# Seven multiplications for eight in 92 instead of 38 weight slabs, all weight sums on GpSimd, and a fifth ring place that is lent

## The chip, the cores and the metric

The kernel runs on one core of a Trainium2 chip. The metric is the device time of one execution in microseconds (us). Three runs of the kernel before took 3034.43, 3034.98 and 3039.52 us, median 3034.98. On this kernel a difference below about 0.2% (6 us) can't be told from none.

## The reference, cut to what matters

Two models run one after the other on 256 tokens of width 1024. The first has two layers over two streams, the latent one (in the code s = 0) and the context (s = 1). The part that matters is its gated feed-forward, of which there are seven: both streams before and after the mixer in layer 0, and in layer 1 both before, and the latent one alone after it.

```python
D_MODEL = 1024
D_FF = 2816
def _swiglu(h, w1, w3, w2):
    return (jax.nn.silu(h @ w1) * (h @ w3)) @ w2
...
        lat = lat + 0.5 * ml[2] * _swiglu(_modulate(lat, norm_ffn1_g[l], ml[0], ml[1]), *ffn1)
        cx = cx + 0.5 * mc[2] * _swiglu(_modulate(cx, norm_ffn1_g[l], mc[0], mc[1]), *ffn1)
...
        lat = lat + 0.5 * ml[8] * _swiglu(_modulate(lat, norm_ffn2_g[l], ml[6], ml[7]), *ffn2)
        if not last:
            cx = cx + 0.5 * mc[8] * _swiglu(_modulate(cx, norm_ffn2_g[l], mc[6], mc[7]), *ffn2)
```

`_modulation` makes nine vectors for each layer from a weight matrix of 1024 x 9216 (the ada weights). The second model has an attention block and a mixture of 32 experts (MoE). All is float32.

## The kernel before, in words

**Slabs.** All dense layers read their weights as slabs of 1 MB, 1024 inputs by 256 outputs. `first_order` writes one list of stages, the plan, and each engine walks it in that order and picks its own part of each stage. A feed-forward (l, s, j) has 11 pairs of a gate and an up slab, then 12 down slabs. SyncE (SP) loads slab after slab into a ring of RING = 4 places, each as soon as the slab that is 4 back has been multiplied. A plain gate or up slab is 16 products of 128x128 by 128x256, with two PE records each (32), and fills one PSUM bank. Four banks go round.

**Halved slabs.** In 38 slabs, the pairs 1 to 10 of (1,0,0) and 2 to 10 of (1,0,1), the slab is cut into four quarters (input half x output half) and the activations into four (token half x input half), and seven quarter products with sums take the place of eight (Winograd's form of Strassen's scheme). A quarter product is 4 products of 128x128 by 128x128, so such a slab has 56 PE records (L1214) and takes two of the four banks. It needs:
- `halves`, once for a feed-forward: four VectorE (DVE) subtractions or additions of 128x512 on the activations;
- `combine`, for each slab: four subtractions of 128x512 on the weights, on GpSimd (POOL, L2597 to L2603). They can begin when the slab is loaded and when the halved slab two before it is done, since their results lie in two buffers. PE waits for them after three of its seven products;
- sums of the products out of PSUM. ScalarE (ACT) copies one product (L1600), then DVE makes four sums, and after an up slab one product of 128x512 of gate and up. ACT's Silu of a gate follows DVE's sums.

**What else rides along.** The ada weights come in two ways. As `ada` stages they are slabs that PE multiplies in 1 us. As `vada` stages, 28 in (0,1,0) and 12 in (0,0,1), one to a slab, DVE multiplies a 1 MB slab by the condition vector in four instructions of 128x1024 (L1901; for every fourth slab the first two are L1898). PE sums them up (`vsum`) and turns them (`turn`), when ACT has copied them. SP's load of a `vada` slab waits until the one four before it has been used, and the ring loads behind it in SP's queue wait too. The other passenger is the recurrence of the mixer: in (0,0,0), (0,1,1) and (1,1,0), for each of four heads, DVE makes decays (`decay`, twice 4.5 us), ACT takes their exponentials (L1676), POOL multiplies keys into them (`times`, L2612 and L2614), and PE takes scores (`score`, L1305 and L1322). `rope` is a chain of DVE steps in (0,1,0), the last of them L1895 x<-x,h. `norm` needs `sum` (one bank, freed by DVE in `inv`), DVE and ACT.

The MoE part at the end loads its weights in pieces of 4 MB.

Of the kernel before, what the change touches and what calls it, by code (L numbers as in the profile page):

```python
# [12 lines left out]
P = 128  # L13
# [13 lines left out]
RING = 4  # L27
AHEAD = 3
# [22 lines left out]
HALVED = {(1, 0, 0): range(1, 11), (1, 0, 1): range(2, 11)}  # L51
ON_POOL = ((1, 0, 0), (1, 0, 1))
# [5 lines left out]


def on_pool(stage):  # L60

    return stage[1:4] in ON_POOL

# [146 lines left out]
def with_halves(plan):  # L210
# [3 lines left out]
    for run in HALVED:  # L214
        l, s, j = run
        mine = [i for i, n in enumerate(slabs) if is_halved(plan[n]) and plan[n][1:4] == run]
        ready = max(n for n in range(slabs[mine[0]]) if plan[n] == ("norm", l, s, 2 * j))
        busy = [n for n in range(slabs[mine[0]]) if plan[n][0] == "gmlp"]
# [4 lines left out]
    return [one for more, stage in zip(before, plan) for one in (*more, stage)]  # L223

# [106 lines left out]
class Counts:  # L331


    def __init__(self, plan):
# [5 lines left out]
        self.halved, self.halved_slab, self.last_halved, self.halves_at, self.combined, self.sums_at, self.halved_gates = (  # L340
            {}, [], {}, {}, {}, {}, set())
        self.combines = {"d": 0, "p": 0}
        for n, stage in enumerate(plan):
# [19 lines left out]
            if kind == "combine":  # L363
                engine = "p" if on_pool(stage[1:]) else "d"
                self.combines[engine] += 1
                self.combined[stage[1:]] = (engine, self.combines[engine])
# [106 lines left out]
def build(nc, a, out):  # L473
    with ExitStack() as ctx:
# [9 lines left out]
        ring = sb("ring", [P, AHEAD + RING + 1, SLAB])  # L484
# [28 lines left out]
        def part(*shape):  # L513
# [282 lines left out]

        def mixed_of(stage, nth):

            m = mixed[nth % 2]
            return m[:, :, 0, :], m[:, :, 1, :], mixed4[stage[1:4] == (1, 1, 0)][nth % 2]  # L800
# [35 lines left out]
        def _(sp):  # L836
            def first():
                for n, stage in enumerate(plan):
# [38 lines left out]
                    if k >= RING:  # L877
                        sp.wait_ge(fb_slab, k - RING + 1)
                    sp.dma_start(ring[:, ring_place(k), 0:width], src).then_inc(w_full[k % RING], 16)
# [13 lines left out]
            for g in range(2, MOE_SLABS // QUAD):  # L893
                if g == 3:
                    sp.wait_ge(fb_slab, at.slabs - RING + 1)
# [207 lines left out]
        def _(pe):  # L1103
# [23 lines left out]
            def first():  # L1127
# [3 lines left out]
                for n, stage in enumerate(plan):  # L1131
# [9 lines left out]
                    def weights():  # L1141

                        k = at.slab[n]
                        pe.wait_ge(w_full[k % RING], 16 * (k // RING + 1))
# [51 lines left out]
                    elif is_halved(stage):  # L1196
                        g = at.group[n]
                        bx = fresh()
                        if g >= 3:
# [8 lines left out]
                        (a11, a12), (a21, a22) = [[hs[stage[2]][:, 4 * k:4 * k + 4, t * P:t * P + P] for k in range(2)]  # L1208
                                                  for t in range(2)]
# [12 lines left out]
                        engine, made = at.combined[stage]  # L1222
                        pe.wait_ge(combined_p if engine == "p" else combined_d, made)
# [1528 lines left out]
```

## Time and profile before

| | us |
|---|---|
| median of 3 runs | 3034.98 |
| profiled execution, its own time | 3039.78 |
| its span | 3038.0 |
| PE busy | 2864.5 (94%) |
| DVE busy | 987.1 (32%) |
| POOL busy | 318.5 (10%) |

A row of the timeline or of the chain of waits gives a start, a duration and what ran; x32 is 32 records, one plain slab. The window view gives busy microseconds of every engine in a stretch. What stands in brackets at the end of a row is how long the engine was idle before it and what released it. The profiled execution was 4.8 us slower than the median; differences are worked out inside the profile and put onto the median.

### The profile page before, as it was taken

The page shows a single profiled execution, that of the slowest core. Times are in us where ns is not written, and L with a number is a line of the kernel's source. Part 1 is how long each engine was busy: PE and PEld are TensorE (multiplying, and loading weights), DVE is VectorE, ACT ScalarE, POOL GpSimd, SP SyncE. Part 2 cuts the span into 40 slices and gives each one's busy share as a digit, 9 for nine tenths or more (in the row PEclk, how much of TensorE's full clock was granted, in tenths as well). Part 3 has the DMA queues.
Part 4 walks back from the last instruction along what each step waited for, and adds up shares of the span by engine and source line. Part 5 has one row for each costly group of instructions (what it writes and reads, how often), then busy time and mean ns, then how long its engine had stood idle before and what let it go on. Part 6 is the DMA issues. An engine that isn't in the chain of part 4 may idle for free.

```text
span 3038.0 us, 38593 instructions
## 1 busy us (share of the span) xinstructions
PE 2864.5 (94%) x16882; PEld 2420.1 (80%) x16882; DVE 987.1 (32%) x1846; ACT 550.3 (18%) x822; POOL 318.5 (10%) x344
## 2 busy tenths in 40 slices
PE   8999999999999999999999999999999999866666
PEld 6888888888888788889888888889988888533432
DVE  3764034331433315333014433523146412210111
ACT  2101222123211101010023206210012340200000
POOL 0000011100121000058001210028100000000000
PEclk9999999999999999999999999999999999988887
DMA  9774443344334566464444344364433228899998
GB/s 402 270 273 171 153 146 133 128 144 153 138 138 131 202 235 230 173 236 166 154 153 153 135 142 153 127 234 168 153 126 136 99 104 339 368 430 430 430 432 361
DMA packets 74139, 641.40 MB, mean 211 GB/s; under 512 B 8304, under 2 KB 9584, under 8 KB 21232
## 3 DMA queue, kind: packets, MB, share of 16 engines
q1 hardware_dynamic: 71376, 631.55, 54.9%
q10 hardware_dynamic: 2592, 7.33, 0.6%
q8 instruction: 136, 2.23, 0.3%
q14 instruction: 35, 0.29, 0.0%
HBM read 637.80 MB, written 1.05 MB: 210 GB/s over the span
## 4 chain that ended last, share of the span: by engine, by line
PE 85%; DMA 13%; DVE 1%; issue 0%; ACT 0%; SPq 0%; DVEq 0%; ACTq 0%
PE ps L1236 34%; PE ps L1258 18%; DMA ring<-in_w_moe 12%; PE ps L1214 8%; PE ps L1433 7%; PE ps L1246 3%; PE ps L1269 3%; PE ps L1463 2%; PE ps L1034 2%; PE ps L1322 1%; DMA ring<-in_w_ada 1%; PE ps L1440 1%; PE ps L1056 1%; PE ps L1161 1%; PE ps L1408 0%; PE ps L1411 0%
## 5 line engine op out<-in xcount | busy, mean ns | idle before, releaser
L1236 PE MATMUL ps<-ring 128*128 128x256 f32 x2560 | 560.7, 380 | 0.1
L1236 PEld LDWEIGHTS ps<-ring 128*128 128x128 f32 x2560 | 485.5, 191 | 67.8 <-issue 1.9
L1258 PE MATMUL ps<-work,ring 128*128 128x256 f32 x2464 | 537.8, 380 | 0.0
L1258 PEld LDWEIGHTS ps<-work,ring 128*128 128x128 f32 x2464 | 466.5, 190 | 64.0 <-issue 2.1
L1236 PE MATMUL ps<-h,ring 128*128 128x256 f32 x2240 | 497.3, 384 | 5.0 <-DVE rs L1898 2.2
L1236 PEld LDWEIGHTS ps<-h,ring 128*128 128x128 f32 x2240 | 429.3, 193 | 68.3 <-issue 6.6
L1895 DVE TENSOR_TENSOR work<-work,ps 128x512 f32<-128x512 f32 (+4 forms) x286 | 133.7, 467 | 631.1 <-PE ps L1236 389.4
L2612 POOL TENSOR_TENSOR work<-work 128x128 f32<-128x128 f32 x168 | 100.1, 632 | 1194.7 <-ACT work L1676 1194.7
L1433 PE MATMUL ps<-h,ring 128*128 128x256 f32 x928 | 205.0, 379 | 0.5 <-DVE h L1901 0.5
L1433 PEld LDWEIGHTS ps<-h,ring 128*128 128x128 f32 x928 | 174.9, 190 | 27.4 <-issue 4.2
L1895 DVE TENSOR_TENSOR work<-work 128x128 f32<-128x128 f32 (+4 forms) x468 | 171.1, 418 | 49.5 <-ACT eb L1678 24.9
L1901 DVE SCALAR_TENSOR_TENSOR work<-work,ring 128x1024 f32<-128x1024 f32 x140 | 173.5, 1280 | 1.7
L1214 PE MATMUL ps<-work,ring 128*128 128x128 f32 x1216 | 142.0, 275 | 0.0
L1214 PEld LDWEIGHTS ps<-work,ring 128*128 128x128 f32 x1216 | 138.8, 192 | 0.0
L1610 ACT ACTIVATE work<-ps 128x512 f32<-128x512 f32 x58 | 34.6, 597 | 471.4 <-PE ps L1236 471.3
L1034 PE MATMUL ps<-work 128*32 128x256 f32 x992 | 73.7, 455 | 36.2 <-DMA work<-in_w_moe 35.9
L1034 PE MATMUL ps<-ring,work 128*32 128x256 f32 x1024 | 72.1, 444 | 36.5 <-DMA ring<-in_w_moe 36.4
L2597 POOL TENSOR_TENSOR ring<-ring 128x512 f32<-128x512 f32 x38 | 48.3, 1270 | 496.9 <-DMA ring<-in_w 462.5
L1901 DVE SCALAR_TENSOR_TENSOR x<-ps,mod,x 128x256 f32<-128x256 f32 x48 | 21.0, 479 | 232.2 <-PE ps L1258 164.0
L1034 PEld LDWEIGHTS ps<-work 128*32 128x32 f32 x992 | 41.2, 130 | 67.1 <-issue 54.3
L1034 PEld LDWEIGHTS ps<-ring,work 128*32 128x32 f32 x1024 | 40.4, 127 | 67.2 <-issue 54.7
L2537 DVE COPY work<-ps 128x128 f32<-128x128 f32 x32 | 9.3, 292 | 216.5 <-PE ps L1043 216.5
(302 smaller groups left out, 2729.1 us busy)
## 6 DMA issues: line engine op xcount, KB each, us to landing
ring<-in_w SPq DMA_DIRECT2D x182, 1024.0 KB, 4.8
work<-in_w_moe SPq DMA_DIRECT2D x22, 4096.0 KB, 33.4
ring<-in_w_moe SPq DMA_DIRECT2D x22, 4096.0 KB, 33.4
ring<-in_w_in SPq DMA_DIRECT2D x80, 1024.0 KB, 4.8
ring<-in_w SPq DMA_DIRECT2D x56, 896.0 KB, 4.5
work<-in_w_ada SPq DMA_DIRECT2D x40, 1024.0 KB, 6.8
ring<-in_w_ada SPq DMA_DIRECT2D x32, 1024.0 KB, 5.1
ring<-in_w_out SPq DMA_DIRECT2D x16, 1024.0 KB, 4.8
```

What stands on the lines that cost most here:

```text
L1034: last = nc.tensor.matmul(ps[i * CAP:i * CAP + CAP, g % 2, 0:256], hg[:, q % 2, k, e * CAP:e * CAP + CAP], w[i][:, k * 256:k * 256 + 256], ...
L1214: last = nc.tensor.matmul(ps[:, b, place * P:place * P + P], weight[:, k, :], act[:, k, :], start=(k == 0), stop=(k == 3), skip_group_chec ...
L1236: last = nc.tensor.matmul(ps[:, b, c * L:c * L + L], w[:, k * L + c * P:k * L + c * P + P], hs[cols][:, k, :], start=(k == 0), stop=(k == ...
L1246: last = nc.tensor.matmul(ps[:, b, t * L:t * L + L], hs[stage[2]][:, k, t * P:t * P + P], w[:, k * L:k * L + L], start=(k == 0), stop=(k = ...
L1258: last = nc.tensor.matmul(ps[:, b, c * L:c * L + L], w[:, k * L + c * P:k * L + c * P + P], hid[:, k0 + k, :], start=(k0 + k == 0 and c == 0),
L1269: last = nc.tensor.matmul(ps[:, b, c * L:c * L + L], w[:, k * L + c * P:k * L + c * P + P], hs[s][:, k, :], start=(k == 0), stop=(k == KD ...
L1433: last = nc.tensor.matmul(ps[:, b, c * L:c * L + L], w[:, k * L + c * P:k * L + c * P + P], hs[0][:, k, :], start=(k == 0), stop=(k == KD ...
L1463: last = nc.tensor.matmul(ps[:, b, c * L:c * L + L], w[:, k * L + c * P:k * L + c * P + P], src[:, k, :], start=(k == 0), stop=(k == kn - 1))
L1895: return nc.vector.tensor_tensor(o, i0, i1, op)
L1901: return nc.vector.scalar_tensor_tensor(o, i0, s, i1, op0, op1)
L2597: nc.gpsimd.tensor_tensor(t3, b12, b22, ALU.subtract).then_inc(pool_own, 1)
L2612: nc.gpsimd.tensor_tensor(keys, keys, k_in, ALU.mult)
```

## The change

- **More slabs are halved**: 92 in place of 38. New are the pairs 3, 5, 7, 9 of (0,1,0), of (0,0,0) and of (1,1,0) (8 slabs each), the pairs 2, 4, 6, 8, 10 of (0,1,1) (10 slabs), and the pairs 1 to 10 of (0,0,1) (20 slabs).
- **All combines are on POOL**, as those that ran before were too (an unused way on DVE is deleted). The first two of a block of halved slabs are put two slabs ahead in the plan, the others one.
- **The ring has five places.** The fifth is the one in which the combined weights lie, so it is a ring place only outside of the stretches from three slabs before the first to the last halved slab of each run. `places` works out each slab's place.
- **The products come in another order.** The last of them now ends in bank `by`, and DVE's sums are five, in a new grouping, and begin only when the whole slab is multiplied. Before, the first three began one product earlier.

```diff
-RING = 4
+RING = 5
...
-HALVED = {(1, 0, 0): range(1, 11), (1, 0, 1): range(2, 11)}
-ON_POOL = ((1, 0, 0), (1, 0, 1))
+HALVED = {(0, 1, 0): range(3, 11, 2), (0, 0, 0): range(3, 11, 2), (0, 1, 1): range(2, 11, 2), (0, 0, 1): range(1, 11), (1, 0, 0): range(1, 11), (1, 0, 1): range(2, 11), (1, 1, 0): range(3, 11, 2)}
+LENT = 4
...
-        at = max([slabs[mine[0] - 2], ready + 1] + ([busy[-1] + 1] if l == 0 else []))
+        read = [n for n in range(slabs[mine[0]]) if plan[n][0] == "gmlp"]
+        at = max([slabs[mine[0] - 4], ready + 1] + ([read[-1] + 1] if l == 0 and read else []))
         before[at].append(("halves", *run))
-        for i in mine:
-            before[max(slabs[i - 1], at)].append(("combine", *plan[slabs[i]]))
+        for n, i in enumerate(mine):
+            lead = 2 if n < 2 or mine[n - 2] < i - 2 else 1
+            before[max(slabs[i - lead], at)].append(("combine", *plan[slabs[i]]))
...
+def places(slabs):
...
+        lent |= set(range(mine[0] - 3, mine[-1] + 1))
...
+        free = [i for i in range(RING) if i != LENT or k not in lent]
+        i = min(free, key=lambda i: (-1 if last[i] is None else last[i], i))
...
-                    if k >= RING:
-                        sp.wait_ge(fb_slab, k - RING + 1)
+                    place, after, _ = at.place[k]
+                    if after is not None:
+                        sp.wait_ge(fb_slab, after + 1)
...
-                        product(bx, 3, b11, a11)
+                        product(bx, 2, b11, a11)
                         product(bx, 0, b21, a12)
                         pe.wait_ge(halves_done, at.halves_at[stage[1:4]] + 1)
-                        product(bx, 2, b22, s4).then_inc(x_mm, 1)
...
-                        product(by, 2, b12, s1)
-                        product(by, 1, t3, s3)
-                        product(by, 0, t2, s2).then_inc(y_mm, 1)
-                        pe.wait_ge(one_out, nth + 1)
-                        product(bx, 1, t4, a22).then_inc(fb_slab, 1)
+                        product(bx, 1, b22, s4).then_inc(x_mm, 1)
+                        pe.wait_ge(combined, nth + 1)
+                        product(by, 2, t2, s2)
+                        product(by, 3, t3, s3)
+                        product(by, 1, b12, s1)
+                        product(by, 0, t4, a22).then_inc(fb_slab, 1)
...
                         dve.wait_ge(one_out, at.halved[n] + 1)
-                        dve.wait_ge(y_mm, at.halved[n] + 1)
...
                         dve.wait_ge(fb_slab, at.slab[n] + 1)
...
+                    if at.lender[k] is not None:
+                        pool.wait_ge(fb_slab, at.lender[k] + 1)
```

How DVE's list changes in (0,1,0), from the end of `rope` (x<-x,h) to the next evacuation of a plain up slab. work<-work,ring is `vada`, work<-work,ps of 128x512 the evacuation of an up slab. Before:

```order
L1895 TENSOR_TENSOR x<-x,h 128x2048
L1901 SCALAR_TENSOR_TENSOR work<-work,ring 128x1024 x4
L1895 TENSOR_TENSOR work<-work,ps 128x512
L1901 SCALAR_TENSOR_TENSOR work<-work,ring 128x1024 x4
L1895 TENSOR_TENSOR mod<-ps,vec 128x4x2 x2
L1898 TENSOR_SCALAR mod<-mod 128x16
L1895 TENSOR_TENSOR h<-h 128x512 x3
L1901 SCALAR_TENSOR_TENSOR work<-work,ring 128x1024 x4
L1895 TENSOR_TENSOR work<-work,ps 128x512
```

The same piece of DVE's list after the change, where the sums of halved slabs read ps in pieces of 128x128 and 128x2x128:

```order
L1913 TENSOR_TENSOR x<-x,h 128x2048
L1913 TENSOR_TENSOR work<-work,ps 128x128 x3
L1913 TENSOR_TENSOR work<-work,ps 128x2x128 x2
L1919 SCALAR_TENSOR_TENSOR work<-work,ring 128x1024 x4
L1913 TENSOR_TENSOR work<-work,ps 128x128 x3
L1913 TENSOR_TENSOR work<-work,ps 128x2x128 x2
L1913 TENSOR_TENSOR work<-work 128x512
L1919 SCALAR_TENSOR_TENSOR work<-work,ring 128x1024 x4
L1913 TENSOR_TENSOR mod<-ps,vec 128x4x2 x2
L1916 TENSOR_SCALAR mod<-mod 128x16
L1913 TENSOR_TENSOR h<-h 128x512 x3
```

Five sums now stand between `rope` and the next `vada`, and six instructions where one evacuation stood.

POOL's list where the first `times` of (0,0,0) stands. Before, it is the first work that POOL has:

```order
L2612 TENSOR_TENSOR work<-work 128x128 [waits dec_out]
L2612 TENSOR_TENSOR work<-work 128x128
L2612 TENSOR_TENSOR work<-work 128x64x2 x2
L2612 TENSOR_TENSOR work<-work 128x32x4 x2
L2612 TENSOR_TENSOR work<-work 128x16x8 x2
```

After the change, with the end of the combine before it and the start of it:

```order
L2604 TENSOR_TENSOR ring<-ring 128x4x128 [waits w_full2,fb_slab]
L2604 TENSOR_TENSOR ring<-ring 128x4x128
L2604 TENSOR_TENSOR ring<-ring 128x4x128 [waits pool_own]
L2604 TENSOR_TENSOR work<-ring 128x512 [waits pool_own]
L2632 TENSOR_TENSOR work<-work 128x128 [waits dec_out]
L2632 TENSOR_TENSOR work<-work 128x128
L2632 TENSOR_TENSOR work<-work 128x64x2 x2
```

Ten combines now stand ahead of it, eight for (0,1,0) and two for (0,0,0), and two more between it and the next `times`.

DVE's list in (0,0,0) from `gmlp` on. Before, the decays (a scan, L1910) follow `gmlp` at once:

```order
L1901 SCALAR_TENSOR_TENSOR pmt<-ps,vec,wsbs 128x256 x4
L1895 TENSOR_TENSOR ring<-pmt,work 128x1024
L1910 SCALAR_TENSOR_TENSOR work<-ring,work 128x256
L1895 TENSOR_TENSOR be<-work 128x2
L1895 TENSOR_TENSOR work<-work 128x128 x2
```

After, with `halves` (work<-h) between:

```order
L1919 SCALAR_TENSOR_TENSOR pmt<-ps,vec,wsbs 128x256 x4
L1913 TENSOR_TENSOR ring<-pmt,work 128x1024
L1913 TENSOR_TENSOR work<-h 128x512 x2
L1913 TENSOR_TENSOR work<-work,h 128x512
L1913 TENSOR_TENSOR work<-h,work 128x512
L1928 SCALAR_TENSOR_TENSOR work<-ring,work 128x256
```

The halved slab that needs them is the next one on PE.

## Rows read from the trace of the kernel before

**Rows 1.** The page: the span, and busy time of the engines.
```profile
span 3038.0 us, 38593 instructions
PE 2864.5 (94%) x16882; PEld 2420.1 (80%) x16882; DVE 987.1 (32%) x1846; ACT 550.3 (18%) x822; POOL 318.5 (10%) x344
PE 85%; DMA 13%; DVE 1%; issue 0%; ACT 0%; SPq 0%; DVEq 0%; ACTq 0%
```

**Rows 2.** The chain that ended last: start, duration, what.
```profile
363.25 55.25 PE ps L1236 x256
...
1341.76 106.41 PE ps L1214 x952
...
2680.30 32.60 DMA ring<-in_w_moe
```

**Rows 3.** Windows: stretch, length; busy PE, PEld, DVE, ACT, POOL; clock; DMA.
```profile
76.00:190.00 114.00, 112.44 (x571) 95.96 (x569) 88.29 (x106) 16.57 (x29) 0.00 (x0) 0.99 0.72 267
...
1340.00:1448.00 108.00, 108.00 (x969) 108.00 (x968) 33.93 (x80) 10.39 (x26) 85.12 (x66) 1.00 0.47 166
...
2660.00:2700.00 40.00, 26.71 (x236) 13.00 (x232) 3.64 (x8) 2.69 (x6) 0.00 (x0) 0.74 1.00 429
```

**Rows 4.** Timeline of DVE in (0,1,0): start, duration, instruction, idle before it.
```profile
86.51 2.29 DVE L1895 TENSOR_TENSOR x<-x,h 128x2048 f32<-128x2048 f32 x1
88.83 5.00 DVE L1901 SCALAR_TENSOR_TENSOR work<-work,ring 128x1024 f32<-128x1024 f32 x4
...
197.29 0.69 DVE L1895 TENSOR_TENSOR work<-work,ps 128x512 f32<-128x512 f32 x1 [4.95 <-PE ps L1236]
```

**Rows 5.** Timeline of DVE in (1,0,0): halves, and sums after a halved up slab.
```profile
1315.11 1.75 DVE L1895 TENSOR_TENSOR work<-work,h 128x512 f32<-128x512 f32 x1
1316.90 0.69 DVE L1895 TENSOR_TENSOR work<-h,work 128x512 f32<-128x512 f32 x1
...
1347.32 1.72 DVE L1895 TENSOR_TENSOR work<-work,ps 128x128 f32<-128x128 f32 x4 [4.83 <-PE ps L1214]
1349.15 0.86 DVE L1895 TENSOR_TENSOR work<-work 128x512 f32<-128x512 f32 x1
```

**Rows 6.** Timeline of POOL beside them, first two steps of one combine.
```profile
1348.19 1.27 POOL L2597 TENSOR_TENSOR ring<-ring 128x512 f32<-128x512 f32 x1 [1.30 <-PE ps L1214]
1349.42 1.72 POOL L2599 TENSOR_TENSOR ring<-ring 128x512 f32<-128x512 f32 x1
```

**Rows 7.** Timeline of ACT in (1,0,0): copy of a product, and Silu.
```profile
1322.98 0.28 ACT L1600 ACTIVATE work<-ps 128x128 f32<-128x128 f32 x1 [10.63 <-PE ps L1214]
1327.48 0.63 ACT L1604 ACTIVATE work<-work 128x512 f32<-128x512 f32 x1 [4.23 <-DVE work L1895]
```

**Rows 8.** PE waiting for the turn behind rope, and for an ada slab.
```profile
90.58 1.06 PE L1186 MATMUL ps<-vec,pmt 128*128 128x4 f32 x8 [1.56 <-ACT pmt L1593]
...
1047.31 1.93 PE L1161 MATMUL ps<-ring 128*32 128x256 f32 x16 [1.61 <-DMA ring<-in_w_ada]
```

**Rows 9.** Heads: POOL's times, and PE's first score behind them.
```profile
434.65 8.29 POOL L2612 TENSOR_TENSOR work<-work 128x128 f32<-128x128 f32 x14 [434.21 <-ACT work L1676]
442.90 1.26 POOL L2614 TENSOR_TENSOR work<-work 128x512 f32<-128x512 f32 x1
...
447.75 0.60 PE L1305 MATMUL ps<-ident,work 128*128 128x128 f32 x4
...
796.18 1.26 POOL L2614 TENSOR_TENSOR work<-work 128x512 f32<-128x512 f32 x1
...
801.02 0.38 PE L1305 MATMUL ps<-ident,work 128*128 128x128 f32 x2
...
1646.46 1.27 POOL L2614 TENSOR_TENSOR work<-work 128x512 f32<-128x512 f32 x1
...
1649.16 0.38 PE L1305 MATMUL ps<-ident,work 128*128 128x128 f32 x2
```

**Rows 10.** Waits of the DMA queue on SyncE: us in total, times, longest.
```profile
SPq L846 <- DVE work L1901: 65.1, 14, 12.6
```

More of the change, by code:

```diff
@@ L217, in with_halves @@
         ready = max(n for n in range(slabs[mine[0]]) if plan[n] == ("norm", l, s, 2 * j))
-        busy = [n for n in range(slabs[mine[0]]) if plan[n][0] == "gmlp"]
-        at = max([slabs[mine[0] - 2], ready + 1] + ([busy[-1] + 1] if l == 0 else []))
+        read = [n for n in range(slabs[mine[0]]) if plan[n][0] == "gmlp"]
+        at = max([slabs[mine[0] - 4], ready + 1] + ([read[-1] + 1] if l == 0 and read else []))
         before[at].append(("halves", *run))
-        for i in mine:
-            before[max(slabs[i - 1], at)].append(("combine", *plan[slabs[i]]))
+        for n, i in enumerate(mine):
+            lead = 2 if n < 2 or mine[n - 2] < i - 2 else 1
+            before[max(slabs[i - lead], at)].append(("combine", *plan[slabs[i]]))
     return [one for more, stage in zip(before, plan) for one in (*more, stage)]
+def places(slabs):
+    lent = set()
+    for run in HALVED:
+        mine = [k for k, stage in enumerate(slabs) if is_halved(stage) and stage[1:4] == run]
+        lent |= set(range(mine[0] - 3, mine[-1] + 1))
+    last, used = [None] * RING, [0] * RING
+    rows, lender = [], {}
+    for k in range(len(slabs)):
+        free = [i for i in range(RING) if i != LENT or k not in lent]
+        i = min(free, key=lambda i: (-1 if last[i] is None else last[i], i))
+        if k in lent:
+            lender[k] = last[LENT] if k - 1 not in lent else lender[k - 1]
+        rows.append((i, last[i], used[i]))
+        used[i] += 1
+        last[i] = k
+        if k in lent and k + 1 not in lent:
+            last[LENT] = k
+    name = {i: AHEAD + n for n, i in enumerate(sorted(range(RING), key=lambda i: last[i]))}
+    return [(name[i], after, n) for i, after, n in rows], lender, name[LENT], {name[i]: last[i] for i in range(RING)}
 def first_order():
@@ L339, in __init__ @@
         self.ada_slab, self.summed, self.out2_at = {}, {}, {}
-        self.halved, self.halved_slab, self.last_halved, self.halves_at, self.combined, self.sums_at, self.halved_gates = (
-            {}, [], {}, {}, {}, {}, set())
-        self.combines = {"d": 0, "p": 0}
+        self.halved, self.halved_slab, self.last_halved, self.halves_at, self.sums_at, self.halved_gates = {}, [], {}, {}, {}, set()
+        self.place, self.lender, self.lent, self.last_in = places([stage for stage in plan if is_slab(stage)])
         for n, stage in enumerate(plan):
@@ L2033, in first, with products @@
                     elif is_halved(stage):
                         which, bx, by = int(kind == "up"), at.group[n] % 4, (at.group[n] + 1) % 4
-                        both, total = part_sums[:, which], sil[:, which, :]
-                        pair = both[:, 0:4, :].rearrange("p (a b) n -> p a b n", b=2)[:, :, 0, :]
+                        five = part_sums[:, which]
+                        c1, c2 = (five[:, 1:5, :].rearrange("p (c t) n -> p c t n", t=2)[:, :, t, :] for t in range(2))
+                        def products(b, place, n=1):
+                            return ps[:, b, place * P:(place + n) * P]
@@ L2044, in first @@
-                        tt(total[:, 0:3 * P], total[:, 0:3 * P], ps[:, bx, 0:3 * P], add).then_inc(ev_d, 1)
+                        own(tt(five[:, 0, :], five[:, 1, :], products(by, 2), add))
+                        tt(five[:, 4, :], five[:, 0, :], products(by, 3), add).then_inc(dve_own, 1)
+                        third = S.next(dve_own)
+                        tt(five[:, 3, :], five[:, 0, :], products(by, 1), add).then_inc(dve_own, 1)
+                        fourth = S.next(dve_own)
+                        dve.wait_ge(dve_own, third)
```

83 lines of the change are left out of this document (33 added, 50 removed).

## The prediction

> **What bounds the kernel now.** I read the page first. PE is busy for 94% of the span and makes 85% of the chain that ended last; DVE is at 32% and POOL at 10% [rows 1]. Then the chain itself: until the MoE part it is one PE group after another, and from there on the 4 MB loads, each some 33 us long [rows 2]. That last part is paced by its loads and begins when the work before it is done, so time won or lost before it comes through in full. PE's pace in the chain is 55.25 / 8 = 6.91 us for a plain slab and 106.41 / 17 = 6.26 us for a halved one [rows 2]. The windows tell what the means of the page hide: in (0,1,0) DVE is busy for 88.3 of 114 us with POOL idle, and in the halved part of (1,0,0) POOL is busy for 85.1 of 108 us with DVE at 33.9 [rows 3]. These two loads have never stood in one place; the change puts them together.
>
> **Part 1, what halving gives.** 92 - 38 = 54 slabs become 0.65 us shorter: 54 x 0.65 = 35 us less on PE. This is on the path throughout, unless another engine is late.
>
> **Part 2, what a halved slab costs DVE and POOL.** After each slab DVE makes its sums, 1.72 us, and after an up slab the product, 0.7 to 0.86 us [rows 5]; a plain pair had one evacuation of 0.69 us [rows 4]. So a halved pair adds 2 x 1.72 + 0.8 - 0.7 = 3.5 us to DVE. The sums were four instructions and are now five; I take the same 1.7 us (0.3 us more at most). POOL has four subtractions of 1.27 us, 5.1 us for a slab undisturbed [rows 6].
>
> **Part 3, DVE and POOL hold each other up.** This decides the sum. The product that takes 0.69 us elsewhere took 0.86 at 1349.15, beside POOL; it began while POOL's instruction of 1348.19 still ran to 1349.46. POOL's next one took 1.72 us in place of 1.26 [rows 5, 6]: it waited for DVE and then ran whole. The subtraction of `halves` took 1.75 us beside POOL and 0.69 us once POOL was done [rows 5]. The three figures say that such instructions run one after the other, never side by side. The sums, which read PSUM, stay at 1.72 us beside POOL. A `vada` reads two tensors in SBUF and takes 5.0 us for its four [rows 4]; its neighbour on POOL would cost it one subtraction, 1.2 us, for each that falls beside it, and cost POOL about the same back. So a combine beside a `vada` costs each of them 4 to 5 us. The bound below is 0, if instructions of this length share; above, 5 us each. I take 4.8, since all three rows point there.
>
> The Trainium skill (SBUF — State Buffer, section "Who interferes with whom") says that a DVE instruction with two SBUF inputs contends with a GpSimd instruction that reads SBUF, and that one with at most one SBUF input does not. By this rule, the trace agrees, with 0.86 for 0.69 us and 1.72 us unmoved. Without the rule the time would be that of the first rival.
>
> **Part 4, by feed-forward**, each against its time before, the gain of part 1 included.
>
> (0,1,0), 8 slabs halved. (a) Around `rope`: ACT is in `rope` until DVE ends it at 88.8, then came Silu, the copy, and PE's turn at 90.6, with PE waiting 1.56 us [rows 4, 8]. Now ACT's copy of a product (0.28), DVE's sums (1.72) and the Silu (0.63) stand between [rows 5, 7], and the combine of pair 5 falls beside `rope` and the `vada` before it (3 to 5). The turn comes 6 to 8 us later. (b) Pair 5 needs two banks for each slab; one is that of `sum`, which DVE frees behind a `vada`, and its sums need ACT, which is in `norm`: 3 to 6 us. (c) Pairs 7 and 9: per four slabs DVE has 4 x 5.0 of `vada`, 2 x 1.72 + 0.8 of sums, 0.7 of a plain pair, 0.3 of turns: 25.2 us, and with 8 subtractions of POOL beside it, 8 x 1.2, 35. PE needs 2 x 6.91 + 2 x 6.26 = 26.3, before 27.6. DVE may lag by one slab before PE stands, since each sum must be ready when PE comes to the slab after next: (35 - 27.6) x 2 - 7 = 8 us. All in all 6 to 8, 3 to 6, and 8, less 2.6 for the first two pairs halved: **+15**. Without part 3 it would be +3.
>
> (0,0,0), 8 slabs. `halves` comes behind `gmlp`, one slab's start before it is needed: 1.7 us of `gmlp`, 1.2 and then 4 x 0.7 after PE has begun the slab, which has 1.8 us of work that needs no halves. PE stands 4.5 us. Behind it the decays are late by it and by one set of sums. `times` takes 8.29 + 1.26 us, and its end at 444.2 had 3.6 us of slack to the score at 447.75 [rows 9]: that goes, and 1 us more is lost. **0** in sum (-5.2 + 5.5).
>
> (0,1,1), 10 slabs. `halves` has two slabs of time, but delays the decays by 2.8 us and, with a combine beside them, by some 4 more. `times` ended at 797.4 and the score came at 801.0 [rows 9]: 3.6 us of slack, and 1.3 go with two shorter slabs, so PE stands about 4.5 us at the first head. At the others the slack is that of four slabs. **-2** (-6.5 + 4.5).
>
> (1,1,0), 8 slabs. The slack at the first head is 1649.2 - 1647.7 = 1.5 us [rows 9], and a set of sums plus the wait for a bank costs 4 us. **-1**.
>
> (0,0,1), 20 slabs, all of them from pair 1 on, and 7 `vada` among the last 12. The first 8 bring 5 us. In the last 12 POOL has 12 x 5.1 + 7 x 4.6 = 93 us of work and waiting, PE 12 x 6.26 = 75; a lead of some 5 us is there at the start: 13 us over. The `sum` and `norm` of the next context, between pairs 9 and 10, take a bank from the scheme of two per slab; DVE must do sums, `vada` and `inv` before PE has it: 2.5 + 4, and 4 more for ACT's norm. -13 + 13 + 10 = +10, of which some 2 overlap: **+8**. Without part 3: -5.
>
> (1,0,0) and (1,0,1): the same combines on the same engine. The sums end 1 us later after the slab, with 4 us of room. **0**.
>
> **The ring.** PE waited 1.61 us for an `ada` load before (0,0,1) [rows 8]; a similar spot is ahead of (1,0,0). A fifth place there means one more slab loaded ahead, 1.05 MB / 429 GB/s = 2.4 us at the rate of the MoE part [rows 3]; I take 3 us each, as the gate behind also comes sooner: **-6** (0 to -8). In the MoE part the loads stay the bound: 0.
>
> **Sum.** 15 + 0 - 2 - 1 + 8 - 6 = +14. On the profiled execution 3039.8 + 14 = 3053.8, on the median 3035.0 + 14 = **3049**. The profile ran 4.8 us above the median; I take the difference over unchanged.
>
> **The rivals.**
> 1. *DVE and POOL hardly disturb each other*, since a `vada` leaves POOL enough room: +3 - 1 - 4 - 2 - 5 - 6 = -15, so 3020. For it: the 14 short instructions of `times` ran beside a DVE instruction in 8.29 us in the usual way [rows 9]. Against it: the three figures of part 3. On the other side of no change from my forecast, it decides where a combine beside a `vada` costs less than about 2 us to DVE.
> 2. *All is hidden*: -35 - 6 = -41, 2994. DVE and POOL would have to find room in the four-slab budget of (c), where without any contention DVE is at 25.2 of 26.3 us.
> 3. *The lag of DVE reaches the loads.* SP waits for DVE before it loads a `vada` slab, 65.1 us in all and up to 12.6 at once [rows 10], and the ring loads stand behind it. The ring covers three slabs, about 20 us. If DVE's lag in (0,1,0) comes near it, each further us is lost on PE, and the combines come late as well: I put 8 us more on (0,1,0), 8 on (0,0,1) and 5 on each of three head stages, +31: 3080.
>
> **How the numbers follow.** The forecast has 0.50, with 3030 to 3068 as its own range from the bounds in part 4; rival 1 has 0.26 (3008 to 3029), rival 2 0.08, rival 3 0.16. 3008 to 3070 leaves out rival 2 and most of rival 3, some 0.2. Faster by over 0.2% (under 3029) is rivals 1 and 2 and the lower edge of the forecast, 0.36; within 0.2%, which is what a measurement can't tell from no change, 0.14; slower 0.50. Cases of both signs hold much of the chance; the likeliest one's own range is the one above.
>
> **What the profile after would show.** L1214's place in the list with about 92 x 56 = 5152 records and slabs of 6.26 us where nothing waits. `vada` instructions (1.28 us before) of up to 2.5 us where POOL works, and POOL's subtractions of up to 2.4; if both keep 1.28 and 1.27, part 3 is wrong. PE idle before halved slabs of (0,1,0) and in the last 12 of (0,0,1), released by DVE and POOL; PE idle for 4 to 5 us in the first halved slab of (0,0,0), behind `halves`. The stretch up to the end of the gates and ups of (0,1,0), before at 197.3 us [rows 4], at about 212. What would make the forecast wrong above all: sums and `vada` finding gaps that my hand-made order does not see, or POOL doing its combines while DVE waits for PE.

## The result, and the profile after the change

The kernel after the change takes 3048.53 us (median of 6 runs, 3046.68 to 3050.47); the kernel before took 3034.7 beside it (6 runs, 3031.05 to 3039.52). The ratio is 1.0049, with a 95% interval of 1.0037 to 1.0061: slower by 14 us by the medians and by 15 by the ratio. The forecast was 3049 us, +14. Its total was right; several of its terms were not, and their errors cancelled, as the traces show.

The page of the kernel after: span, busy time, and the chain that ended last [rows 1].

```profile
span 3046.8 us, 41857 instructions
PE 2839.5 (93%) x18178; PEld 2437.9 (80%) x18178; DVE 1149.1 (38%) x2174; ACT 563.8 (19%) x876; POOL 634.2 (21%) x560
PE 79%; DMA 11%; DVE 6%; issue 1%; ACT 1%; POOL 1%; SPq 0%; DVEq 0%; ACTq 0%; POOLq 0%
```

PE has 25 us less work, and the span is 8.8 us longer (the profile of before ran 4.8 us above its median). DVE and POOL now stand in the chain with 7% together.

Windows of the kernel after: the stretch of (0,1,0) of [rows 3], and the halved part of (1,0,0), which now begins at 1354.5. Columns as in [rows 3].

```profile
76.00:190.00 114.00, 96.90 (x638) 87.33 (x638) 105.50 (x125) 16.89 (x33) 48.44 (x27) 0.91 0.59 219
1354.50:1462.50 108.00, 108.00 (x961) 107.81 (x961) 37.33 (x100) 10.39 (x26) 84.06 (x65) 1.00 0.49 165
```

In (0,1,0) PE falls from 112.4 busy us to 96.9 and its granted clock from 0.99 to 0.91, while DVE rises from 88.3 to 105.5. In (1,0,0) PE runs as before.

Timeline of PE in (0,1,0) after the change: start, duration, group, and the idle time before it with its releaser. L1207 is the turn, x32 a plain slab.

```profile
97.62 1.87 PE L1207 MATMUL ps<-vec,pmt 128*128 128x4 f32 x8 [10.05 <-ACT pmt L1611]
99.35 17.05 PE L1254 MATMUL ps<-ring 128*128 128x256 f32 x64
...
127.30 2.02 PE L1234 MATMUL ps<-ring 128*128 128x128 f32 x16 [2.55 <-DVE rs L1916]
...
137.80 9.71 PE L1254 MATMUL ps<-ring 128*128 128x256 f32 x32 [4.02 <-DVE work L1913]
147.35 0.95 PE L1207 MATMUL ps<-vec,pmt 128*128 128x4 f32 x8
148.16 7.15 PE L1254 MATMUL ps<-ring 128*128 128x256 f32 x32
```

The wait at the turn was 1.56 us [rows 8] and is 10.05. Two more come at pair 5. Behind the first and the last of them plain slabs run slowly: 17.05 us for two, 9.71 for one, where an undisturbed one takes 7.0 to 7.15. (Before, the two slabs behind the wait of 1.56 us took 15.75.) From 147.35 on no group waits until the gates and ups end at 211.97.

DVE and POOL beside each other there:

```profile
71.19 8.81 DVE L1919 SCALAR_TENSOR_TENSOR work<-work,ring 128x1024 f32<-128x1024 f32 x4
72.56 6.36 POOL L2604 TENSOR_TENSOR ring<-ring 128x512 f32<-128x512 f32 x3 [0.27 <-DMA ring<-in_w]
78.99 2.14 POOL L2604 TENSOR_TENSOR work<-ring 128x512 f32<-128x512 f32 x1
...
129.46 5.99 DVE L1913 TENSOR_TENSOR h<-x,rs 128x256 f32<-128x256 f32 x8 [0.48 <-ACT rs L1661]
130.99 4.18 POOL L2604 TENSOR_TENSOR ring<-ring 128x512 f32<-128x512 f32 x3 [13.61 <-DMA ring<-in_w]
...
170.13 16.75 DVE L1919 SCALAR_TENSOR_TENSOR work<-work,ring 128x1024 f32<-128x1024 f32 x8
```

Four `vada` instructions, 5.0 us before [rows 4], take 8.81 beside one combine, and POOL's last step 2.14 in place of 1.27 [rows 6].

How the whole moved, stage by stage, from the starts of the same PE groups in both traces. Positive is later; halving's gain is included.

| stage | forecast | measured |
|---|---|---|
| (0,1,0), end of gates and ups 197.09 to 211.97 | +15 | +14.9 |
| (0,0,0) | 0 | +2.2 |
| (0,1,1) | -2 | +0.7 |
| ahead of (0,0,1), fifth place | -3 | -2.9 |
| (0,0,1), gates and ups | +8 | +2.7 |
| ahead of (1,0,0), fifth place | -3 | -4.7 |
| halved slabs of (1,0,0) and (1,0,1) | 0 | 0 |
| (1,1,0) | -1 | +1.1 |
| behind (1,1,0), to the first halved slab of (1,0,1) | 0 | -3.1 |
| sum | +14 | +10.8 |

The last dense group before the MoE part starts 10.7 us later; in the two profiles the MoE loads then give back 1.9 us. By the medians of the six runs each the loss is 14 us.

The -3.1 is not the change's. Two stretches of plain slabs ran slowly in the profile of before and not in that of after: 8.76 us for 7.17 at 1904.25 (granted clock 0.81), and 15.80 for 14.41 at 2001.82. The version with four ring places, below, runs both at 7.17 and 14.42 us, so the fifth place is not what helps there. A third such stretch lies in (0,0,1). Together they are 4.8 us, which is what the profiled execution of before lay above its median.

### The profile page after: what moved, and what is told of

Read it like the earlier page. It is cut to its first block, busy times and chain, and to the rows that moved or that the text cites. A ratio compares the mean times of both kernels' runs of the same rounds, so it can differ in the third digit from the quotient of the medians.

```text
span 3046.8 us, 41857 instructions
## 1 busy us (share of the span) xinstructions
PE 2839.5 (93%) x18178; PEld 2437.9 (80%) x18178; DVE 1149.1 (38%) x2174; ACT 563.8 (19%) x876; POOL 634.2 (21%) x560
## 3 DMA queue, kind: packets, MB, share of 16 engines
q8 instruction: 146, 2.39, 0.3%
## 4 chain that ended last, share of the span: by engine, by line
PE 79%; DMA 11%; DVE 6%; issue 1%; ACT 1%; POOL 1%; SPq 0%; DVEq 0%; ACTq 0%; POOLq 0%
PE ps L1254 20%; PE ps L1276 18%; PE ps L1234 15%; DMA work<-in_w_moe 11%; PE ps L1451 7%; PE ps L1264 3%; PE ps L1287 3%; PE ps L1481 2%; DVE work L1919 2%; PE ps L1055 2%; DVE work L1913 2%; PE ps L1340 1%; PE ps L1077 1%; DMA ring<-in_w_ada 1%; PE ps L1458 1%
## 5 line engine op out<-in xcount | busy, mean ns | idle before, releaser
L2604 POOL TENSOR_TENSOR ring<-ring 128x512 f32<-128x512 f32 x276 | 385.0, 1423 | 1105.4 <-DMA ring<-in_w 1057.2
L1276 PEld LDWEIGHTS ps<-work,ring 128*128 128x128 f32 x2464 | 466.1, 190 | 65.6 <-issue 2.1
L1254 PE MATMUL ps<-ring 128*128 128x256 f32 x1728 | 384.6, 384 | 4.1 <-DVE work L1913 4.0
L1913 DVE TENSOR_TENSOR work<-work,ps 128x128 f32<-128x128 f32 (+3 forms) x567 | 188.0, 371 | 530.3 <-PE ps L1234 254.5
L1254 PEld LDWEIGHTS ps<-ring 128*128 128x128 f32 x1728 | 330.5, 193 | 51.4 <-DVE work L1913 4.2
L1234 PE MATMUL ps<-work,ring 128*128 128x128 f32 x2944 | 349.1, 277 | 4.7 <-DVE work L1913 4.1
L1234 PEld LDWEIGHTS ps<-work,ring 128*128 128x128 f32 x2944 | 341.4, 194 | 5.0 <-DVE work L1913 4.3
L1254 PE MATMUL ps<-h,ring 128*128 128x256 f32 x1344 | 294.9, 380 | 7.1 <-ACT h L1668 4.9
L1913 DVE TENSOR_TENSOR work<-work 128x128 f32<-128x128 f32 (+3 forms) x495 | 210.8, 475 | 44.4 <-ACT eb L1696 16.9
L1451 PE MATMUL ps<-h,ring 128*128 128x256 f32 x928 | 204.9, 379 | 0.5 <-DVE h L1919 0.5
L2632 POOL TENSOR_TENSOR work<-work 128x128 f32<-128x128 f32 x168 | 101.9, 643 | 278.6 <-ACT work L1694 278.6
L1234 PE MATMUL ps<-h,ring 128*128 128x128 f32 x1056 | 133.7, 281 | 9.5 <-DVE work L1913 9.5
L1234 PEld LDWEIGHTS ps<-h,ring 128*128 128x128 f32 x1056 | 126.5, 196 | 13.5 <-DVE work L1913 10.8
L2604 POOL TENSOR_TENSOR work<-ring 128x512 f32<-128x512 f32 x92 | 126.8, 1378 | 7.2
```

What stands on the lines that cost most here:

```text
L1234: last = nc.tensor.matmul(ps[:, b, place * P:place * P + P], weight[:, k, :], act[:, k, :], start=(k == 0), stop=(k == 3), skip_group_chec ...
L1254: last = nc.tensor.matmul(ps[:, b, c * L:c * L + L], w[:, k * L + c * P:k * L + c * P + P], hs[cols][:, k, :], start=(k == 0), stop=(k == ...
L1276: last = nc.tensor.matmul(ps[:, b, c * L:c * L + L], w[:, k * L + c * P:k * L + c * P + P], hid[:, k0 + k, :], start=(k0 + k == 0 and c == 0),
L1451: last = nc.tensor.matmul(ps[:, b, c * L:c * L + L], w[:, k * L + c * P:k * L + c * P + P], hs[0][:, k, :], start=(k == 0), stop=(k == KD ...
L1913: return nc.vector.tensor_tensor(o, i0, i1, op)
L2604: return nc.gpsimd.tensor_tensor(o, i0, i1, ALU.subtract)
```

## The experiments

Two theories stood against each other. Mine: DVE instructions with two SBUF inputs and POOL's subtractions hold each other up, and this, not the amount of work, makes the loss. The rival: the loss is made by what stands in DVE's and ACT's lists, in order, and would be there without any contention. Times are medians; ratios are to the kernel before on the same chip, with 95% intervals.

**The ring and the new order of products alone**, with the 38 halved slabs of before.

```diff
-HALVED = {(0, 1, 0): range(3, 11, 2), ..., (1, 0, 0): range(1, 11), (1, 0, 1): range(2, 11), (1, 1, 0): range(3, 11, 2)}
+HALVED = {(1, 0, 0): range(1, 11), (1, 0, 1): range(2, 11)}
```

> The changed kernel with the 38 halved slabs of before; the fifth place, the new order of the products and DVE's five sums stay. My theory: the ring is worth 7 to 8 us at the two spots with ada slabs (PE reached the first gate behind them 3.1 and 2.6 us earlier in the trace of after, and the first halved slab of (1,0,0) 2.0 us earlier again), so about 3027, ratio 0.9975. Rival: what was won there in the trace belongs to the halved slabs beside it, not to the ring: within 2 us of before.

Measured: 3025.72 us, ratio 0.9970 (0.9957 to 0.9983), some 9 us faster. PE no longer waits for an `ada` load ahead of (0,0,1) [rows 8]:

```profile
1047.08 14.41 PE L1254 MATMUL ps<-h,ring 128*128 128x256 f32 x64 [1.27 <-ACT h L1668]
```

So the 54 new halved slabs, which take some 35 us of work off PE, make the kernel 23 us slower than it would be without them: 3048.5 against 3025.7.

**The ring without its fifth place**, all 92 slabs halved.

```diff
         lent |= set(range(mine[0] - 3, mine[-1] + 1))
+    lent = set(range(len(slabs)))
...
-        if k in lent and k + 1 not in lent:
-            last[LENT] = k
...
```

> The changed kernel with four ring places throughout, the fifth never used for slabs. Theory: 3048.5 + 7 = 3056. Rival (the fifth place plays no part): 3048 to 3050.

Measured: 3054.12 us, ratio 1.0066 (1.0046 to 1.0086), four runs. The waits for `ada` loads are back, 1.42 us ahead of (0,0,1) and 2.28 ahead of (1,0,0). The fifth place is worth 5 to 6 us here by the difference of the medians; the intervals of the two ratios overlap. In the traces the last feed-forward with halved slabs, (1,0,1), starts 7.9 us later with four places (2021.90 for 2014.01).

**Without the halved slabs of (0,1,0).**

```diff
-HALVED = {(0, 1, 0): range(3, 11, 2), (0, 0, 0): ...
+HALVED = {(0, 0, 0): ...
```

> The changed kernel with (0,1,0) not halved at all, the other 84 slabs as they are. Theory: (0,1,0) alone costs 14.9 us (its last gate and up slab ended at 197.1 us before and at 212.0 after), so the rest of the change is slightly a gain: 3048.5 - 15 = 3034. Rival: the delay there is made up later, since a stage that begins later finds its loads and its passengers ready; then 3040 or more.

Measured: 3032.56 us, ratio 0.9995 (0.9984 to 1.0006). Eight slabs out of 54 carry 16 of the 23 us, and the rival, that the delay is made up later, is out.

**Without those of (0,0,1).**

```diff
-... (0, 0, 1): range(1, 11), ...
```

> The kernel after without the 20 halved slabs of (0,0,1). In the traces (0,0,1) became 2.7 us longer with them (my forecast had 8 us), so the theory gives 3045 to 3047 us, on the kernel before 1.003 to 1.005. By the forecast's own figure it would be 3040.

Measured: 3044.12 us, ratio 1.0027 (1.0015 to 1.0039). By the medians (0,0,1) costs 4.4 us, by the ratios 6.7 with a wide interval. Both traces begin the stage at 1064.63; its gates and ups end at 1228.94 after the change and at 1224.46 here. So the stage costs 4.5 us there, between my reading of the first comparison (2.7) and the forecast (8). The table's 2.7 was too small because the kernel before had run the first two slabs of this stage in 16.20 us, at a granted clock of 0.86, where both other traces have 14.4: the base was not clean, by 1.8 us.

**One pair of (0,1,0) left out.** First pair 3, then pair 5.

```diff
-(0, 1, 0): range(3, 11, 2)
+(0, 1, 0): (5, 7, 9)
```

> The kernel after with the pairs 5, 7 and 9 of (0,1,0) halved and 3 not. If the stall at the turn behind rope (+7.9 us) and those of pair 5 (+9.6) have causes of their own, the first goes and the second stays: end of the gates and ups of (0,1,0) at 203 to 206 us in place of 212, with PE idle before pair 5. Rival, that what DVE still owes from pair 3 makes the stalls of pair 5: nothing is left of either, and it ends at 195 to 199.

```diff
-(0, 1, 0): range(3, 11, 2)
+(0, 1, 0): (3, 7, 9)
```

> The kernel after with the pairs 3, 7 and 9 of (0,1,0) halved and 5 not. With causes of their own: PE still waits some 10 us for ACT at the turn (97 us), then nothing, and the gates and ups of (0,1,0) end at 202 to 205 us in place of 212. Rival, that the lag of DVE only moves on to the next halved pair: PE waits before pair 7 and the stretch ends at 208 or later.

Measured, one run each: the gates and ups end at 207.43 without pair 3 and at 203.59 without pair 5, in place of 211.97. PE's groups with a wait of over 1 us, without pair 3:

```profile
89.97 1.06 PE L1207 MATMUL ps<-vec,pmt 128*128 128x4 f32 x8 [1.56 <-ACT pmt L1611]
109.40 1.10 PE L1295 MATMUL ps<-h,ones 128*128 128x256 f32 x4 [2.77 <-DVE h L1913]
...
122.21 3.45 PE L1234 MATMUL ps<-ring 128*128 128x128 f32 x16 [4.00 <-DVE rs L1916]
134.12 8.86 PE L1254 MATMUL ps<-ring 128*128 128x256 f32 x32 [3.99 <-DVE work L1913]
```

Without pair 5 the one at the turn is the only one:

```profile
97.74 1.87 PE L1207 MATMUL ps<-vec,pmt 128*128 128x4 f32 x8 [10.06 <-ACT pmt L1611]
```

Each stall goes with its own pair, and none moves on to the pairs 7 and 9: the rivals of both runs are out. The two are not quite independent. With the gain of 1.3 us that halving brings for each pair taken back, pair 5 costs 211.97 - 203.59 + 1.3 = 9.7 us behind pair 3's stall, and pair 3 5.8 on top of pair 5. Alone pair 5 costs 14.2 (207.43 - 197.09 + 3 x 1.3), which is why the first run missed its band of 203 to 206. A reading that fits, and that no run tests, is that DVE has then had no stall of PE in which to catch up. By the same sum pair 3 alone costs 203.59 - 197.09 + 3 x 1.3 = 10.4.

**POOL writes and reads nothing.** Four fills in place of the four subtractions, in (0,1,0) and (0,0,1). This version leaves out the combined weights there, so its results are not the right ones, and the MoE part may choose other experts; stages ahead of it are read.

```diff
+                    if stage[2:5] in ((0, 1, 0), (0, 0, 1)):
+                        nc.gpsimd.memset(t3, 0.01)
+                        nc.gpsimd.memset(b12, 0.01)
+                        nc.gpsimd.memset(t2, 0.01)
+                        nc.gpsimd.memset(t4, 0.01).then_inc(combined, 1)
+                        continue
```

> The kernel after, with one change: in (0,1,0) and (0,0,1) the four subtractions of each combine are replaced by four fills of the same places, which read nothing (the weights of the halved slabs there are then not the right ones; the routing of the MoE part may differ, so stages ahead of it are read and not the end). Theory of mutual hold-up (part 3 of the prediction): the four vada instructions beside POOL, 8.8 to 8.9 us after the change, go back to about 5.0, and the end of the gates and ups of (0,1,0) comes at 201 to 207 us in place of 212; the stretch of (0,0,1) from pair 1 to pair 10 gets 5 to 11 us shorter. Rival, that DVE's work in its order alone makes the stalls: vada 5.0 or not, (0,1,0) ends at 210 to 213 and (0,0,1) shrinks by less than 2 us. Rival, that vada slows down for its loads or its place in memory: it stays near 8.8.

Measured, one run: the gates and ups of (0,1,0) end at 196.0, and (0,0,1) takes 148.95 us from its first group to its first down slab, in place of 164.31. Both gains are larger than the theory's own bands (201 to 207, and 5 to 11 us). But a fill takes 0.53 us where a subtraction takes 1.27, so this run made POOL idle as well. Hence a control.

**As before it, but POOL as long at work**: nine fills for a combine.

```diff
-                        nc.gpsimd.memset(t3, 0.01)
+                        for _ in range(6):
+                            nc.gpsimd.memset(t3, 0.01).then_inc(pool_own, 1)
+                            pool.wait_ge(pool_own, S.next(pool_own))
```

> As pool_fills (weights of the halved slabs of (0,1,0) and (0,0,1) not the right ones), but with nine fills for a combine in place of four, so that POOL takes as long for one as with its subtractions (some 5 us in place of 2) and still reads nothing. Theory that reading by both engines is the cause: vada stays at 5.0 us for four, and the gates and ups of (0,1,0) end within 2 us of the run with four fills (196.0 us). Rival, that the late end of the combines was what PE lost by, and the short fills only hid it: it ends at 203 us or later.

Measured, one run: POOL takes 4.95 us for a combine (89.27 to 94.22). The timeline of PE, the turn and the end of the stretch:

```profile
92.92 1.87 PE L1207 MATMUL ps<-vec,pmt 128*128 128x4 f32 x8 [5.96 <-ACT pmt L1611]
...
197.25 19.16 PE L1276 MATMUL ps<-work,ring 128*128 128x256 f32 x88
```

The groups of `vada` between 60 and 230 us (count, busy us, mean ns of one), in the kernel after and then with four fills (the means are what counts, some records are missing):

```profile
L1919 DVE SCALAR_TENSOR_TENSOR work<-work,ring 128x1024 f32<-128x1024 f32 x66 | 98.4, 1532 | 0.8
```

```profile
L1919 DVE SCALAR_TENSOR_TENSOR work<-work,ring 128x1024 f32<-128x1024 f32 x78 | 96.7, 1281 | 0.9
```

With nine fills the mean is 1280 ns too. So POOL's time of 5 us for a combine costs 1.3 us at most, and subtractions that read SBUF, in place of fills, cost 14.7 (211.97 to 197.25), single runs both. Three versions with the same (0,1,0) end it at 211.97, 212.30 and 212.61, so 14.7 is far outside of what runs scatter by. (0,0,1) takes 148.98 us, the same as with four. Of the wait of 10.05 us at the turn, 4.93 (four fills) to 5.96 (nine) stay when POOL reads nothing (before the change it was 1.56): that part is the order of work in DVE and ACT behind `rope`, as in step (a). The rival theory holds for it, and mine for the rest.

**The pairs moved to where DVE has room**: 70 halved slabs in place of 92. Out are the pairs 3 and 5 of (0,1,0), pair 3 of (0,0,0) and of (1,1,0), pair 2 of (0,1,1), and the pairs 5 to 10 of (0,0,1).

```diff
+HALVED = {(0, 1, 0): range(7, 11, 2), (0, 0, 0): range(5, 11, 2), (0, 1, 1): range(4, 11, 2), (0, 0, 1): range(1, 5), (1, 0, 0): range(1, 11), (1, 0, 1): range(2, 11), (1, 1, 0): range(5, 11, 2)}
```

> The changed kernel, halved only where the trace of after shows no PE wait: pairs 7 and 9 of (0,1,0), 5, 7, 9 of (0,0,0) and of (1,1,0), 4 to 10 by twos of (0,1,1), 1 to 4 of (0,0,1), and layer 1's two as before: 38 + 4 + 6 + 8 + 8 + 6 = 70 slabs. Theory: what costs is where a halved slab meets rope, a sum with norm, vada beside every slab, or the first head; without these the 32 new slabs bring up to 0.65 us each, less some waits at the heads: -15 to -20, with the ring -7: 3010 to 3018. Rival 1 (DVE and POOL are in each other's way wherever slabs are halved in layer 0): about 3027, as the ring alone. Rival 2 (all waits move to the next meeting point): above 3030.

Measured: 3008.04 us, ratio 0.9910 (0.9895 to 0.9925), faster than both kernels and 2 us below its own band (3010 to 3018). Both rivals are out. The window of (0,1,0):

```profile
76.00:190.00 114.00, 112.44 (x679) 99.20 (x678) 107.34 (x129) 17.73 (x33) 32.80 (x16) 0.99 0.73 277
```

DVE is busy for 107.3 of 114 us, more than in the kernel after (105.5), and PE loses nothing: 112.44 us as before [rows 3]. The hold-up is still there, with `vada` at a mean of 1432 ns between 60 and 230 us, but no PE group waits for it. DVE at 94% was no bound here: each lag was worked off before the next set of sums was due.

**Three more pairs of (0,0,1)** on top of that, 5, 7 and 9, each with a plain pair behind it.

```diff
-(0, 0, 1): range(1, 5)
+(0, 0, 1): (1, 2, 3, 4, 5, 7, 9)
```

> later_pairs with the pairs 5, 7 and 9 of (0,0,1) halved as well, alternating with plain pairs beside vada. Six slabs at 0.65 us: 3004 to 3006 us if DVE keeps up, 3008 or more if the waits of (0,0,1) come from pair 5 on whatever lies between.

Measured: 3005.15 us, ratio 0.9910 (0.9894 to 0.9926). Against the run before it, on another chip, the medians can't be told apart; in the traces the first slab of (1,0,0) comes at 1277.09 in place of 1281.09, the 4 us of six slabs, and no wait of PE is new. By its trace this is the fastest version.

**And one more pair in each of four other feed-forwards**: pair 10 of (0,1,0), (0,0,0) and (1,1,0), pair 9 of (0,1,1).

```diff
-(0, 1, 0): range(7, 11, 2), (0, 0, 0): range(5, 11, 2), (0, 1, 1): range(4, 11, 2), ... (1, 1, 0): range(5, 11, 2)
+(0, 1, 0): (7, 9, 10), (0, 0, 0): (5, 7, 9, 10), (0, 1, 1): (4, 6, 8, 9, 10), ... (1, 1, 0): (5, 7, 9, 10)
```

> later_pairs with seven more pairs halved, where its trace has no wait: pair 10 of (0,1,0), of (0,0,0) and of (1,1,0), pair 9 of (0,1,1), and the pairs 5, 7, 9 of (0,0,1). 14 slabs at 0.65 us are 9 us: 2999 to 3003 us if all is hidden. Rival, that two halved pairs in a row or one more beside vada bring DVE's lag back: 3006 or more.

Measured: 3027.09 us, ratio 0.9979 (0.9970 to 0.9988). My expectation (2999 to 3003) missed by some 25 us. The rival had the right side but not the engine that costs most: DVE's lag makes waits of 1.19 and 2.39 us, POOL's list makes 6.75 and 7.36. Timeline of POOL in (0,0,0), `times` (L2632, L2634) and the combine behind it, and PE's group that waits for it:

```profile
527.59 8.75 POOL L2632 TENSOR_TENSOR work<-work 128x128 f32<-128x128 f32 x14 [5.48 <-ACT work L1694]
...
536.30 1.27 POOL L2634 TENSOR_TENSOR work<-work 128x512 f32<-128x512 f32 x1
...
537.52 3.70 POOL L2604 TENSOR_TENSOR ring<-ring 128x512 f32<-128x512 f32 x3
541.30 1.26 POOL L2604 TENSOR_TENSOR work<-ring 128x512 f32<-128x512 f32 x1
```

```profile
542.62 5.49 PE L1234 MATMUL ps<-work,ring 128*128 128x128 f32 x24 [6.75 <-POOL work L2604]
```

The combine of a pair that follows another halved pair at once has a lead of one slab in the plan and not two, and `times` of the next head stands ahead of it in POOL's list: 10 us. The same costs 7.36 us in (0,1,1) at 908.94. At the start of (0,0,1) this run is 22.0 us behind later_pairs. In (1,1,0) the added pair brings no such wait. Whether a longer lead alone would cure it was not tried.

## Why the prediction was right, point by point

- **What halving gives.** In the (0,1,0) stretch without a wait, 147.35 to 211.97, the gates and ups took 64.62 us; the same list took 67.23 before. 2.6 us for four slabs are 0.65 each, as forecast.
- **Sums.** Five instructions take 1.47 us, not the 1.7 taken from four. They stay at 1.47 beside POOL, as said. Here I was 0.2 us too high for each slab.
- **Mutual hold-up.** Right in kind: the control run with nine fills shows it. The size was too high: a combine beside four `vada` instructions costs DVE 8.81 - 5.0 = 3.8 us, not 4.8, and eight `vada` instructions beside two combines took 16.75 in place of 10.0, 0.85 us for each subtraction and not 1.2. "One after the other, never side by side" is not exact: a `vada` and a subtraction alone are 1.28 and 1.27, together 2.55, and side by side each pair took 2.13 (POOL's last step beside `vada`).
- **(0,1,0), (a)**: 6 to 8 us forecast. The group behind the turn started at 91.49 and now starts at 99.35, +7.9, but this holds the gain of 1.3 us of pair 3. Its whole cost, with the slow slabs behind the stall, is 10.4 by the run without pair 5. Mis-sized.
- **(b)**: 3 to 6 forecast, 9.7 measured by leaving pair 5 out. Mis-sized. Both places that I named are there (the bank of `sum` at 127.30; ACT in `norm` at 137.80). What I left out is that `norm`'s own DVE steps also read SBUF twice: eight of them took 5.99 us beside a combine, 2.77 alone. I had also left out the slow stretch behind a stall, 9.71 for 7.15 us.
- **(c)**: 8 forecast, -2.6 measured: no wait, and the gain in full. Mis-sized. I let all combines of the pairs 7 and 9 fall beside `vada` in a steady state. Those of pair 7 ran at 131 to 147 us, while PE stood and just behind: one beside the steps of `norm`, one beside a `vada` (7.90 us for 5.0), and what they cost DVE fell into the stalls of (b). Only those of pair 9 met `vada` where PE ran, 6.75 us once. Without it DVE's four slabs are 25.2 us, with it some 32 where PE took 27.6 before; a lag of 4 to 6 us is less than one slab.
- **The stage as a whole** was right by luck. Its +14.9 is 10.4 + 9.7, less 4 x 1.3 for four pairs halved. Against the middles of the forecast (7, 4.5 and 8, less 2.6, which is 16.9 and of which I took 15), (a) is 3.4 higher, (b) 5.2 higher and (c) 10.6 lower.
- **(0,0,0) and (0,1,1).** Two waits as named. Behind `halves` PE waits 4.08 us (forecast 4.5), at the first score 4.54 (4.5):

```profile
441.03 6.55 PE L1234 MATMUL ps<-work,ring 128*128 128x128 f32 x32 [4.08 <-DVE work L1913]
```

```profile
821.48 0.41 PE L1323 MATMUL ps<-ident,work 128*128 128x128 f32 x2 [4.54 <-POOL work L2634]
```

  Each stage still ended 2 to 3 us later than forecast. The 32 products behind the first wait took 6.55 us, where 3.74 is usual, and the 14 behind the second 2.75 for 1.73.
- **(1,1,0)**: -1 forecast, +1.1 measured. Both waits that I named are there, 2.07 us at 1642.80 for a bank and 2.24 at 1665.35 for the first score, behind `times`; 14 products behind it took 3.12 us for 1.73, which I had left out.
- **(0,0,1)**: +8 forecast, +4.5 against the run without it. I had made POOL the bound (93 us of work for 75). No wait there is for POOL; all are for DVE's sums. Four of them, 9.5 us together, stand behind a `vada`, and the fifth (1.07 us at 1228.94) behind ACT's `norm`. With fills on POOL the four are gone, and the fifth is 1.96. The longest, in the kernel after:

```profile
1174.52 8.76 DVE L1919 SCALAR_TENSOR_TENSOR work<-work,ring 128x1024 f32<-128x1024 f32 x4
1183.31 1.47 DVE L1913 TENSOR_TENSOR work<-work,ps 128x128 f32<-128x128 f32 x5
```

```profile
1184.83 3.79 PE L1234 MATMUL ps<-h,ring 128*128 128x128 f32 x16 [3.66 <-DVE work L1913]
1188.41 4.90 PE L1234 MATMUL ps<-work,ring 128*128 128x128 f32 x32
...
1195.83 3.74 PE L1234 MATMUL ps<-work,ring 128*128 128x128 f32 x32
```

  The sums stand behind a `vada` that POOL stretches to 8.76 us, and PE behind the sums.
- **The ring**: -6 forecast; -7.6 at the two spots of the table, -9 in the run with the ring and the new products (interval -13 to -5), and 5 to 6 us by the medians when the place is taken away. Right in its place, some 2 us too small.
- **The rivals.** Rival 1 said 3020 without contention. The run with four fills, which takes it out of two feed-forwards, gave 3017.6; its end is not to be trusted, but its two stages alone are 16.0 and 15.4 us shorter, and 3048.5 less these is 3017. The contention decided the sign, as the forecast had it. Rival 3 did not come: SP's waits for DVE grew from 65.1 us [rows 10] to

```profile
SPq L866 <- DVE work L1919: 154.3, 24, 17.1
```

  with 17.1 at once, just within the some 20 us that the ring covers, and PE waits for no slab of (0,1,0).

## What to carry to other kernels

Ask of each pair of engines not only how busy they are but whether their instructions read the same memory at the same time: here that turned a 35 us saving of TensorE work into a loss, with every engine but TensorE below 40% on the page. Of a change that is made in many places, cost each place by itself and keep those whose cover is there: 76 halved slabs beat 92 by 43 us. A term that sums a queue's work over a stretch is only a bound on the wait; which instruction stands ahead of which decides it.

## What was not expected of the hardware

**A stall of TensorE costs more than its length.** Windows of the kernel after, behind the wait at 441.03, behind the turn, and at 1184 (the number ahead of the DMA share is the granted clock):

```profile
97.00:119.00 22.00, 21.38 (x91) 18.43 (x92) 21.48 (x22) 4.69 (x9) 10.48 (x6) 0.81 0.58 210
...
441.00:448.00 7.00, 6.97 (x38) 6.97 (x39) 4.33 (x20) 0.28 (x1) 0.00 (x0) 0.59 0.00 0
1184.00:1194.00 10.00, 9.17 (x56) 9.17 (x57) 8.70 (x13) 1.18 (x3) 6.13 (x5) 0.66 0.13 53
```

PE had been idle for 10.05, 4.08 and 3.66 us, and ran for a part of the next slab at the lower of its two levels, 1.2 in place of 2.4 GHz: 17.05 us for two plain slabs in place of 14, 6.55 for 3.74, and 3.79 + 4.90 for 1.95 + 3.74. That is 3 us for each of the three stalls in this trace. It is not a fixed price: behind the same wait of 4.08 us other versions took 5.46 to 6.75 us for the 32 products, and behind the 2.55 us at 127.30, 16 products took 2.02 us, the usual time. The wait of 1.56 us at the turn was followed by two plain slabs in 15.75 us in six traces, that of before among them, and in 14.06 in a seventh (without the halved slabs of (0,1,0)). What decides that stays open. The forecast had no term for it.

**DVE's shortest instructions wait for POOL too.** The scan of a decay takes 0.69 us alone and 1.61 beside a combine, and the step of two elements in a row behind it 1.04 in place of 0.16 (timeline of DVE in the last experiment, ahead of a combine and beside it):

```profile
510.30 0.69 DVE L1928 TENSOR_TENSOR_SCAN work<-ring,work 128x256 f32<-128x256 f32 x1
511.02 0.16 DVE L1913 TENSOR_TENSOR be<-work 128x2 f32<-128x2 f32 x1
...
517.97 1.61 DVE L1928 TENSOR_TENSOR_SCAN work<-ring,work 128x256 f32<-128x256 f32 x1
519.61 1.04 DVE L1913 TENSOR_TENSOR be<-work 128x2 f32<-128x2 f32 x1
```

The price is the rest of POOL's instruction, some 0.9 us, whatever DVE's own length. By the Trainium skill (SBUF — State Buffer, section "Who interferes with whom") such a DVE instruction contends with a GpSimd instruction that reads SBUF; that nine fills, which write and don't read, left `vada` at 1280 ns fits it.

**One input in SBUF is no safeguard.** The prediction took it that only a DVE instruction with two SBUF inputs is held up. The sums, with one input in PSUM, bear that out. But `TENSOR_SCALAR`, which reads one tensor, is held up too: in the kernel after, two of them alone and beside a combine took

```profile
122.81 1.41 DVE L1916 TENSOR_SCALAR work<-work,ring 128x1024 f32<-128x1024 f32 x2
...
1187.96 2.80 DVE L1916 TENSOR_SCALAR work<-work,ring 128x1024 f32<-128x1024 f32 x2
```

and the one of 128x16 took 1.25 us at 111.06, beside POOL, in place of 0.17. Fills touch it as well, though they left `vada` alone: in the run with nine fills the two took 2.16 us at 75.48, and two of POOL's fills beside them 0.95 and 1.07 us in place of 0.53.
